# Gate products as 64x64 quadrants, row products in two PSUM banks, and new engine orders, in an eight-core f32 decoder layer

## The diff under test

The gates of a tile become four 64 x 64 quadrant matmuls per 512 columns, the diagonal of the array for r and the off-diagonal for i, so that i lands with its two heads exchanged over the partitions; r and i have two PSUM banks each and stand in PSUM together, and the last 12 columns of both go as two small full products into a bank of their own. ScalarE reads i in two calls of 64 partitions. The xr product takes the 1024 prompt columns as two matmuls of 512; the sample's 8 columns are added to the rows of the shift's product (10 instead of 2 columns are turned) and scaled once for all four tiles in `smp_rows`. The program orders of all engines, the PSUM banks, the order of ring pieces, and the tiles behind which gt_f is computed (`GT_F_BEHIND`, one block later) are new. The first part of the scaled x that VectorE makes is 512 columns instead of 344. Not shown: the sizes of two buffers, the names of semaphores and the slot of one wait.

```diff
@@ -36,8 +36,10 @@
 SCAN_W = SMP_HALO + HALO + TB - 2
 SEED = SMP_HALO - 1
 SCAN_SMP = SMP_HALO
-XG, GG = TOK // 3, 346
-assert 3 * XG == TOK and SCAN_W <= 3 * GG <= ROW_W
+XG = TOK // 3
+BANK = 512
+TAIL = SCAN_W - SEQ
+assert 3 * XG == TOK and 2 * BANK == SEQ
...
 N_ADA = 6 * KD
@@ -62,7 +64,7 @@
 FF_BLOCKS = D_FF // 256
 VECTORS = {"sh_m": SH_M, "gt_m": GT_M, "sc_f": SC_F, "sh_f": SH_F}
 PLACES = [(("sh_m", 0), 2), (("sh_m", 1), 3), (("gt_m", 0), 0), (("gt_m", 1), 1), (("v", 0), 2), (("sc_f", 0), 3),
-          (("sc_f", 1), 0), (("sh_f", 0), 1), (("sh_f", 1), 3), (("yg", 0), 0), (("u", 0), 2), (("out", 0), 1),
+          (("sc_f", 1), 0), (("yg", 0), 1), (("u", 0), 3), (("sh_f", 0), 0), (("sh_f", 1), 2), (("out", 0), 1),
...
-
-BANKS = [("xr0", (0, 1, 2)), ("xr1", (3, 4, 5))]
+GT_F_BEHIND = (6, 7, 8, 9, 10, 11, 12, 13)
+
+
+BANKS = [("xr0", (0, 1)), ("xr1", (2, 3))]
 for _q in range(len(SCALES)):
     BANKS += [(f"strip{_q}", (6,)), (f"scale{_q}", (7,))]
 BANKS += [("ss_x0", (6,)), ("ss_x1", (7,)), ("ss_x2", (6,)), ("sh_m", (7,)), ("shift", (6,)), ("shifts", (7,)),
-          ("xr2", (0, 1, 2)), ("gt_m", (6,)), ("gr0", (3, 4, 5)), ("gi0", (3, 4, 5)), ("gr1", (3, 4, 5)),
-          ("gi1", (3, 4, 5)), ("sc_f", (7,)), ("xr3", (0, 1, 2)), ("gr2", (3, 4, 5)), ("gi2", (3, 4, 5)),
-          ("v0", (6,)), ("v1", (7,)), ("gr3", (3, 4, 5)), ("sh_f", (6,)), ("gi3", (3, 4, 5)), ("vt", (0,)),
-          ("vts", (1,)), ("yg0", (2,)), ("yg1", (7,)), ("u0", (0,)), ("u1", (2,)), ("ss_rg", (1,)), ("mix", (6,)),
-          ("mixs", (0,)), ("out", (3, 4, 5)), ("ss_sg", (1,)), ("ss_o", (2,)), ("y", (3, 4, 5, 0, 1)),
-          ("ss_y", (2,))]
+          ("xr2", (0, 1)), ("gt_m", (6,)), ("gs0", (7,)), ("gr0", (2, 3)), ("gi0", (4, 5)), ("gs1", (7,)),
+          ("gr1", (2, 3)), ("gi1", (4, 5)), ("xr3", (0, 1)), ("gs2", (7,)), ("gr2", (2, 3)), ("gi2", (4, 5)),
+          ("sc_f", (0,)), ("v0", (1,)), ("gs3", (7,)), ("gr3", (2, 3)), ("gi3", (4, 5)), ("v1", (6,)),
+          ("yg0", (0,)), ("yg1", (7,)), ("u0", (0,)), ("vt", (4,)), ("vts", (6,)), ("u1", (1,)), ("ss_rg", (3,)),
+          ("sh_f", (2,)), ("out", (3, 4, 5)), ("mix", (6,)), ("mixs", (7,)), ("ss_sg", (1,)), ("ss_o", (2,)),
+          ("y", (3, 4, 5, 0, 1)), ("ss_y", (2,))]
...
             def conv_input(j, k):
@@ -447,13 +449,11 @@
                     claim(pe, f"xr{j}")
                 pe.wait_ge(w_xr_in[k // 2 + 4 * (j // 2)], 16)
                 pe.wait_ge(S["x_first"] if k == 0 else S["x_scaled"], k + 1)
-                bank = three(f"xr{j}", XG)
-                for i in range(3):
+                bank = two(f"xr{j}")
+                for i in range(2):
                     if i == 1 and k == 0:
                         pe.wait_ge(S["x_scaled"], 1)
-                    if i == 2:
-                        pe.wait_ge(S["smp_scaled"], SCALE_OF[k] + 1)
-                    last = mm(bank[:, i, :], w_xr[:, k, P * j:P * j + P], hm[:, k, XG * i:XG * i + XG],
+                    last = mm(bank[:, BANK * i:BANK * i + BANK], w_xr[:, k, P * j:P * j + P], hm[:, k, BANK * i:BANK * i + BANK],
                               start=k == 0, stop=k == KD - 1)
                 if k == KD - 1:
                     last.then_inc(full_of(f"xr{j}"), 1)
...
             def shift_strips():
 
-                pe.wait_ge(S["sh_ready"], 1)
+
+                pe.wait_ge(S["sh_ready"], 3)
+                pe.wait_ge(S["smp_scaled"], len(SCALES))
                 bank = claim(pe, "shift")
                 for k in range(KD):
                     s = k % 4
@@ -491,17 +493,28 @@
                 pe.wait_ge(S["strip_s_kept"], 1)
                 bank = claim(pe, "shifts")
                 for j in range(JB):
-                    last = mm(bank[:, 2 * j:2 * j + 2], strip_s[:, P * j:P * j + P], pick[:], start=True, stop=True)
+                    last = mm(bank[:, (2 + TB) * j:(2 + TB) * (j + 1)], strip_s[:, P * j:P * j + P], pick[:], start=True, stop=True)
                 last.then_inc(full_of("shifts"), 1)
...
-            def gate_product(name, q, j):
+            def gate_products(j):
+
 
                 pe.wait_ge(S["tap_done"], HALO * (j + 1))
-                claim(pe, f"{name}{j}")
-                bank = three(f"{name}{j}", GG)
-                for i in range(3):
-                    last = mm(bank[:, i, :], gates[:, q, j, :], xc[j][:, GG * i:GG * i + GG], start=True, stop=True)
-                last.then_inc(full_of(f"{name}{j}"), 1)
+                bank = claim(pe, f"gs{j}")
+                for q in range(2):
+                    last = mm(bank[:, TAIL * q:TAIL * q + TAIL], gates[:, q, j, :], xc[j][:, SEQ:SCAN_W], start=True, stop=True)
+                last.then_inc(full_of(f"gs{j}"), 1)
+                claim(pe, f"gr{j}")
+                claim(pe, f"gi{j}")
+                for n in range(2):
+                    t0, t1 = BANK * n, BANK * n + BANK
+                    for q, name in enumerate(("gr", "gi")):
+                        for e in range(2):
+                            i, o = HD * e, HD * (e if name == "gr" else 1 - e)
+                            last = mm(two(f"{name}{j}")[o:o + HD, t0:t1], gates[i:i + HD, q, j, i:i + HD],
+                                      xc[j][i:i + HD, t0:t1], start=True, stop=True)
+                        if n == 1:
+                            last.then_inc(full_of(f"{name}{j}"), 1)
 
...
@@ -589,36 +602,26 @@
             inputs(2, 4)
             pe.wait_ge(S["gates_in"], 16)
             pe.wait_ge(S["consts_set"], 13)
-            gate_product("gr", 0, 0)
+            gate_products(0)
+            inputs(2, 5, 6, 7)
+            gate_products(1)
+            inputs(3, 0, 1, 2)
+            gate_products(2)
+            inputs(3, 3, 4, 5, 6, 7)
             vector_half("gt_m", 1)
-            gate_product("gi", 1, 0)
-            inputs(2, 5, 6)
-            gate_product("gr", 0, 1)
-            inputs(2, 7)
-            gate_product("gi", 1, 1)
-            inputs(3, 0, 1, 2)
             vector_half("sc_f", 0)
-            gate_product("gr", 0, 2)
-            inputs(3, 3)
-            gate_product("gi", 1, 2)
-            inputs(3, 4, 5, 6, 7)
             vector_half("sc_f", 1)
             project_pair("v", 0)
+            gate_products(3)
             project_pair("v", 1)
-            gate_product("gr", 0, 3)
-            vector_half("sh_f", 0)
-            v_by_token("vt", 0, CHUNK)
-            v_by_token("vts", CHUNK, TB)
-            gate_product("gi", 1, 3)
-            vector_half("sh_f", 1)
             project_pair("yg", 0)
             project_pair("yg", 1)
             project_pair("u", 0)
+            v_by_token("vt", 0, CHUNK)
+            v_by_token("vts", CHUNK, TB)
             project_pair("u", 1)
             sum_own("ss_rg", sq_own[:, JB:KD, :], JB, mean_h, {0: (S["rg_sq"], 1)})
-            mix_tokens("mix", 0, CHUNK)
-            mix_tokens("mixs", 1, TB)
-
+            vector_half("sh_f", 0)
             claim(pe, "out")
             for k0, name in ((0, "merged_rg"), (JB, "merged_sg")):
                 for o in range(KD):
@@ -632,8 +635,12 @@
                                   start=k == 0 and o % 3 == 0, stop=k == KD - 1, skip_group_check=True)
                     if k0 == JB:
                         last.then_inc(S["out_full"], 1)
-                    elif o == 4:
+                    elif o == 2:
+                        mix_tokens("mix", 0, CHUNK)
+                        mix_tokens("mixs", 1, TB)
+                    elif o == KD - 1:
                         sum_own("ss_sg", sq_own, JB, mean_h, {0: (S["sg_sq"], 1)})
+                        vector_half("sh_f", 1)
...
@@ -747,21 +754,29 @@
                 b = j % 2
                 if j >= 2:
                     act.wait_ge(S["q_done"], j - 1)
+                when_full(act, f"gs{j}")
+                s.activation(rr[:, b, SEQ:SCAN_W], bank_of(f"gs{j}")[:, 0:TAIL], ACT.Tanh, bias=half_ra[:, j:j + 1],
+                             scale=0.5).then_inc(S["r_done"], 1)
                 when_full(act, f"gr{j}")
-                s.activation(groups(rr[:, b, 0:3 * GG], GG), three(f"gr{j}", GG), ACT.Tanh, bias=half_ra[:, j:j + 1],
-                             scale=0.5).then_inc(S["r_done"], 1)
-                act.wait_ge(S["r_done"], j + 1)
+                s.activation(rr[:, b, 0:SEQ], two(f"gr{j}"), ACT.Tanh, bias=half_ra[:, j:j + 1], scale=0.5
+                             ).then_inc(S["r_done"], 1)
+                act.wait_ge(S["r_done"], 2 * j + 2)
                 act.sem_inc(free_of(f"gr{j}"), 1)
 
             def gate_i(j):
                 b = j % 2
                 if j >= 2:
                     act.wait_ge(S["term_done"], j - 1)
+                s.activation(ig[:, b, SEQ:SCAN_W], bank_of(f"gs{j}")[:, TAIL:2 * TAIL], ACT.Tanh, bias=half_ri[:, j:j + 1],
+                             scale=0.5).then_inc(S["i_done"], 1)
                 when_full(act, f"gi{j}")
```

(157 more changed lines are left out.)

33 lines of the change are left out of this document (8 added, 25 removed).

## The program it belongs to

```python
ada = silu(c) @ w_ada + b_ada
sh_m, sc_m, gt_m, sh_f, sc_f, gt_f = split(ada, 6)
hm = rms_norm(x, g_mix) * (1 + sc_m) + sh_m
xr, yg, u, v = split(hm @ w_in, [512, 1024, 1536])
xc, new_buf = causal_conv(xr, conv_state, conv_w, conv_b)      # width 4, per channel
r = sigmoid(block_diag(xc, w_ra, b_ra))                        # 8 heads, each 64 x 64
i = sigmoid(block_diag(xc, w_ri, b_ri))
log_a = 8 * r * log_sigmoid(lru_l)
a, mult = exp(log_a), sqrt(-expm1(2 * log_a))
h = scan(h[t] = a[t] * h[t-1] + mult[t] * i[t] * xc[t])
rg_out = h * gelu(yg)
sg_out = u * (tril(w_s) @ layer_norm(v) + b_s)                 # per chunk of 128 tokens
merged = concat(rms_norm(rg_out, g_rg), rms_norm(sg_out, g_sg))
x = x + gt_m * (merged @ w_out)
hf = rms_norm(x, g_ffn) * (1 + sc_f) + sh_f
x = x + gt_f * (square(relu(hf @ w_ff1)) @ w_ff2)
y = rms_norm(x, g_final)
```

## Where the time went without the edit

| | |
|---|---|
| median of 3 runs (lowest, highest) | 312.49 us (312.4, 313.21) |
| profiled execution, its own time | 312.75 us |
| its span, slowest core (core 4) | 311.2 us |
| spans of the eight cores | 283.8 to 311.2 us |
| TensorE matmuls busy | 293.1 us, 94% |
| VectorE busy | 148.4 us, 48% |
| ScalarE busy | 88.2 us, 28% |
| DMA moved | 80.29 MB, mean 258 GB/s |
| mean granted TensorE clock | cores 0 and 1: 0.99; cores 2 to 7: 0.90 |

### Profiler output for the unedited kernel

The page is one execution under the profiler, slowest core; times in us unless marked ns, Lnnn a source line. Parts: engine busy times, 40 slices in busy tenths (PEclk is TensorE's granted clock), DMA queues, the critical chain, the costliest instruction groups (busy, mean ns, idle before and its releaser), DMA issues.

```text
span 311.2 us, 5629 instructions; the slowest of 8 cores (283.8 to 311.2 us)
## 1 busy us (share of the span) xinstructions
PE 293.1 (94%) x2088; PEld 251.8 (81%) x2088; DVE 148.4 (48%) x340; ACT 88.2 (28%) x125; POOL 9.9 (3%) x42
## 2 busy tenths in 40 slices
PE   0689999999999999999999999999999999999991
PEld 0366665655556777999999999999999999999991
DVE  0414758375585985856365111443334444330155
ACT  2136842034698876841050003200000000000010
POOL 2000000011000201010000000000000000000000
PEclk9999999999999999888888888888888888888997
DMA  6999999999997189999999999975555677600001
GB/s 149 316 319 318 352 327 327 318 343 341 322 339 270 48 295 352 317 293 326 331 336 347 341 342 344 352 280 222 218 193 210 245 270 270 254 20 0 2 0 73
DMA packets 12683, 80.29 MB, mean 258 GB/s; under 512 B 1312, under 2 KB 3504, under 8 KB 6512
## 3 DMA queue, kind: packets, MB, share of 16 engines
q1 hardware_dynamic: 12400, 79.55, 74.5%
q0 software_dynamic: 112, 0.30, 0.2%
q10 hardware_dynamic: 144, 0.08, 0.2%
HBM read 79.07 MB, written 0.85 MB: 257 GB/s over the span
## 4 chain that ended last, share of the span: by engine, by line
PE 93%; DMA 2%; DVE 1%; issue 1%; ACT 1%; DVEq 1%; ACTq 0%
PE psum L654 23%; PE psum L670 22%; PE psum L456 19%; PE psum L514 8%; PE psum L631 6%; PE psum L475 5%; PE psum L503 5%; DMA par_sb<-par 2%; PE psum L543 2%; PE psum L432 1%; PE psum L486 1%; DVE rs L1081 1%; PE psum L465 1%; PE psum L441 1%; DVEq L129 0%
## 5 line engine op out<-in xcount | busy, mean ns | idle before, releaser
L654 PE MATMUL psum<-hf,ring 128*128 128x138 f32 x512 | 74.5, 313 | 0.0
L654 PEld LDWEIGHTS psum<-hf,ring 128*128 128x128 f32 x512 | 73.0, 220 | 0.0
L670 PE MATMUL psum<-hidden,ring 128*128 128x136 f32 x512 | 71.9, 307 | 0.0
L670 PEld LDWEIGHTS psum<-hidden,ring 128*128 128x128 f32 x512 | 70.6, 217 | 0.0
L456 PE MATMUL psum<-hm,w_xr_sb 128*128 128x344 f32 x192 | 62.1, 470 | 2.2 <-DVE hm L936 1.2
L456 PEld LDWEIGHTS psum<-hm,w_xr_sb 128*128 128x128 f32 x192 | 36.2, 195 | 23.1 <-issue 7.3
L1260 DVE TENSOR_TENSOR pre<-psum,rs 128x272 f32<-128x272 f32 x16 | 7.1, 442 | 82.2 <-PE psum L654 82.1
L868 ACT ACTIVATE sq_own<-x 128x544 f32<-128x544 f32 (+2 forms) x3 | 1.4, 499 | 105.7 <-DVE x L1094 105.7
L514 PEld LDWEIGHTS psum<-hm,ring 128*128 128x128 f32 x192 | 24.6, 202 | 0.8 <-issue 0.8
L514 PE MATMUL psum<-hm,ring 128*128 128x138 f32 x192 | 25.0, 295 | 0.0
L1251 DVE SCALAR_TENSOR_TENSOR products<-ring,silu_rows 128x1024 f32<-128x1024 f32 x16 | 18.9, 1219 | 0.0
(11 more groups left out here) (147 smaller groups left out, 216.8 us busy)
## 6 DMA issues: line engine op xcount, KB each, us to landing
ring<-pieces SPq DMA_DIRECT2D x32, 1024.0 KB, 10.6
ring<-pieces SPq DMA_DIRECT2D x15, 2048.0 KB, 15.0
xin<-x SPq DMA_DIRECT2D x8, 516.0 KB, 15.2
ring<-scales SPq DMA_DIRECT2D x8, 512.0 KB, 13.0
w_xr_sb<-w_xr SPq DMA_DIRECT2D x8, 256.0 KB, 20.1
cond_rows_sb<-cond_rows SPq DMA_DIRECT2D x1, 1024.0 KB, 15.8
x<-x SPq DMA_DIRECT2D x1, 544.0 KB, 16.7
y<-y_out SPq DMA_DIRECT2D x2, 272.0 KB, 2.4
```

Source lines behind the costliest of these rows:

```text
L654: last = mm(bank_at(6 + b % 2)[:, EXT * c:EXT * c + EXT], w[:, k, P * c:P * c + P], hf[:, k, :], start=k == 0 and (b > 0 or c == 0), stop= ...
L670: last = mm(tile_at(Y_AT[o]), w[:, c, P * o:P * o + P], hidden[:, b % 2, c, :], start=b == 0 and c == 0 and Y_AT[o][1] == 0, stop=final an ...
```

## Timing with the edit

Faster: a run takes 6.6% less time than it did.

The two kernels are compared over ten executions each; the clocks of 14 of the changed kernel are on record. The kernel before took 312.66 us in the median (311.9 to 313.77), the changed kernel 308.07 us (291.61 to 313.11). The ratio of the runs that the comparison keeps is 0.9337, with a 95% interval of 0.9313 to 0.9362: 291.7 us against 312.7.

The account below looks back on a forecast made before the run. TensorE was taken to bound the kernel: 6.2 us saved, worth 7.6 at the fallen clock, made 8.9 us with 1.3 for the break, or 7.5 if the fall came earlier. Taking 8.3 gave 304.2 us, range 300.5 to 309.

Parts of the forecast that it names:

- the fall as given: The saving of 6.2 us was placed before or near the fall of the granted clock to 0.81.
- The quadrants' price: Gates on TensorE: a tile costs about 2.3 us instead of 3.7, so four tiles save 5.8 us.
- At most 1 us of waiting: Last tile's gates: its taps come just in time, and TensorE waits at most 1 us there.
- way to the other side: Quadrants in different rows not side by side, 4.1 us a tile; ScalarE waits some 2 us; 315 us; slower 0.09.
- The break to be filled: Before the output projection: a 2.2 us break filled with half of a vector's matmuls, 1.3 us back.
- the forecast saving: Whole kernel: 8.3 us, taken between 8.9 and 7.5 us, which depend on when the clock falls.
- the bonus of 1/0.81: If the clock's fall stays at its time, each us saved is worth 1/0.81: 6.2 us become 7.6.
- ScalarE's part: Second gate split in two halves, each as long as the whole, 1.13 us: about 1.3 us more per tile with tail.

## Afterwards

### Why the prediction was partly wrong

**The main cause of the measured outcome.** The ratio of 0.9337, 291.7 against 312.7 us, compares executions in which no core's granted clock fell to 0.81 with executions in which at least two cores' did. The kernel before showed 311.3 to 313.0 us in all 13 executions on that chip whose cores are on record, each with two or four fallen ones; on another chip it showed 287.1 to 288.1 us in seven executions with none. A fallen core takes about 25 us more (310.1 us for core 7, 283.8 us for core 1 of one execution), and one fallen pair sets the time. The changed kernel stayed up in 4 of 14 executions and, timed again later, in 4 of 4. That, and no saved matmul, is the 21 us. The prediction took the fall as given in every execution. It had no term for the chance that no core falls, and this is the step by which its time was missed.

**What keeps the clock up is open.** The quadrants are not needed for it: with whole-array gates in their place, and the second half of the gt_m vector moved back to where it ran earlier, no core fell in four executions. A break of TensorE is not enough for it: with breaks of 0.9, 4.2 and 7.1 us put into the kernel before, cores fell in 20 of 20 executions. The changed kernel with that half vector moved back fell in 5 of 6. The changed kernel itself fell in 10 of 14 and then in 0 of 4, so chance or the chip's condition has a large part. It need not be all: in those last executions the kernel before fell beside it in 7 of 7, a split that equal chances would give once in 330 times, if executions are independent. Which part of the new orders could matter, no run shows.

**The quadrants' price was right, their worth was less.** The prediction took 2.3 us a tile, by the rate of the column tiles, and 5.8 us for four. A tile measured 2.32 to 2.39 us, 1.88 of it for its 16 records; four tiles took 9.4 us on core 1 instead of 14.8. With whole-array gates, and the loads in time in both, the stretch from the first gt_m half to the first feed-forward matmul took 94.3 instead of 90.4 us on cores at full clock. So 3.9 us of the saving reach the end of that stretch, and the rest goes into waits for ScalarE and VectorE: for the squares in front of the output projection TensorE waited 1.4 us with the quadrants and 0.6 without, for `row` of the last tile 2.2 and 1.5 us. The Trainium skill, "TensorEngine Tiling (Array Packing)", "Key Properties", says that different tiles can load and multiply in parallel; the trace agrees, since the quadrants' 8192 record-columns took 1.88 us and the 4096 of whole-array gates 3.5 us, close to four streams at once.

**At most 1 us of waiting was allowed for, and 4.2 us came.** The prediction let TensorE wait at most 1 us for the last tile's taps. On core 1, which stayed at full clock, the change gained only 1.0 us from the first gt_m half (62.94 us before, 63.14 after) to the first feed-forward matmul (154.01 and 153.19). The gates gave 5.4 us. New waits took 4.2: for the taps of tiles 0 and 2 0.46 and 0.81, for `row` 0.25, for the squares behind the longer ScalarE chain 1.39, for a landing piece 0.92, for the second merge 0.33. The prediction had named such waits in front of the output projection, some 2 us, only in its way to the other side.

**The break to be filled was not there.** The prediction read 2.2 us without matmuls between the sum of squares and the output projection of core 4, and counted 1.3 us back for filling them. The chain of waits leaves TensorE there, but TensorE was at work: it ran the token mixing (`mix_tokens`). Its own wait on core 4, in all, and the rows of core 1:

```profile
PE psum L631 <- DVE merged L1087: 0.3, 1, 0.3
```

```profile
135.51 1.66 PE L533 MATMUL psum<-wsT,v_tok 128*64 128x128 f32 x32
137.78 4.99 PE L631 MATMUL psum<-merged,ring 128*128 128x136 f32 x40 [0.61 <-DVE merged L1087]
```

The change put half of a vector in the place of the mixing, and core 1 waits the same 0.61 us. At most 0.3 to 0.6 us were to be had.

**The step that was missing: the ring.** The new order puts the second half of the gt_m vector behind the last xr product. The yg weights take its ring slot, and all loads are issued in one order. The longest wait of the DMA queue for a vector half on core 0, before and after:

```profile
SPq L288 <- PE psum L475: 61.9, 8, 17.8
```

```profile
SPq L290 <- PE psum L475: 71.1, 8, 31.3
```

So the slot came free at 97 to 98 us, and the DMA of core 0 stood at 151, 0 and 0 GB/s from 85 to 100 us. The first output weights, four pieces behind yg and in the slot that yg leaves, were issued at 119.53 us and landed only at 135.9 us on that core. They were 3.3 to 3.8 us late on three of the six cores that stayed up. The granted clock there was then 0.50, the 1.2 GHz level, for 3 to 7 us. The same stretch as above took these cores 92.7 to 94.6 us instead of 89.9 to 90.2. They set the time where none falls, 291.3 us, and make the changed kernel slower than the 287.7 us of the kernel before. With that half vector moved back alone, no core that stayed up waited for a piece, and the slowest of them took 286.4 to 287.1 us instead of 289.5 to 291.0. The one execution without a fallen core took 288.3 us: no kernel measured here beat the 287.1 to 288.1 us of the kernel before at full clock. The Trainium skill, "TensorE: Matmul & The Clock Gate", "What's actually happening", tells that the array's clock goes to 1.2 GHz when it has been idle; the trace agrees.

**At the fallen clock half of the forecast saving came.** Executions with one fallen pair took 307.4 to 309.2 us, some 4 us less than before, where 8.3 us were forecast. Core 7, fallen in both profiles, reached the feed-forward blocks at 163.41 us before and 158.94 us after, and ended at 310.1 and 306.1 us. Two terms were not there: the 1.3 us for the break, and the bonus of 1/0.81 for each us saved ahead of a fall that stays put. The fall did not stay put, it went from 112 to 271 us before and from 109.5 to 269.5 us after. It lasted some 160 us in both and ended ahead of the kernel, so by these times a us saved ahead of it is worth one us. The new waits were 1.2 us for the taps and 0.4 for a piece on core 7; a slower TensorE hides the others, which is why 4 us were left there and 1 us at full clock. Seven of these nine executions lie in the forecast range of 300.5 to 309 us, near its upper end; the four without a fallen core, at 291.6 to 292.5 us, lie outside.

**ScalarE's part was sized right.** The prediction gave each half of the split i gate the time of the whole. The two halves took 1.11 us each, as long as the whole had (1.13), and each small tail 0.26 to 0.27 us.

### What to carry to other kernels

Before ranking two kernels, list every core's granted clock for every execution; where a clock state is worth 25 us and a change 4, compare cores of the same state, and do it on the same chip. When an order of work is changed, follow each ring slot: the last reader of a piece decides when the next load starts, and where loads are issued in one order everything behind it waits too. A gap in the chain of waits is not idle time of the engine that it leaves: look at what that engine ran meanwhile. Packing the two 64-wide heads of both gates as quadrants took 1.88 us instead of 3.5 for the same columns, near the factor of two that the half of zeros leaves, but the freed time counts only as far as the engines behind it and the loads can follow.
